# Final RMSNorm scaling split between ScalarE and VectorE, and a new order of the last residual products

**Profile.** How to read it: one execution, slowest core, us unless ns; L and a number is a source line. 1 busy time by engine, 2 the same in 40 slices (tenths; PEclk the granted TensorE clock), 3 DMA queues, 4 the chain that set the end, 5 groups by cost and what they waited for, 6 DMA issues and landing times.

```text
span 1322.2 us, 21660 instructions; the slowest of 8 cores (1315.9 to 1322.2 us)
## 1 busy us (share of the span) xinstructions
PE 1255.1 (95%) x7558; PEld 670.3 (51%) x7558; DVE 765.4 (58%) x1478; ACT 587.5 (44%) x1088; POOL 45.2 (3%) x87
## 2 busy tenths in 40 slices
PE   3299999999999999999999999999999999999995
PEld 0156565555555555555444444554545555554543
DVE  4287856545445454577657657854545445454567
ACT  5349443433333333466443555533333333333474
POOL 0001000000000000000000000000000000000000
PEclk9999999999999999999999999999999999999998
DMA  9999936434243342502000016511303031100024
GB/s 256 193 151 171 152 53 118 92 63 96 52 78 65 64 80 49 96 1 45 20 1 1 1 32 120 105 33 32 59 7 64 1 64 29 36 1 0 1 108 164
DMA packets 23880, 91.08 MB, mean 69 GB/s; under 512 B 2768, under 2 KB 10192, under 8 KB 15696
## 3 DMA queue, kind: packets, MB, share of 16 engines
q0 software_dynamic: 9392, 67.34, 28.7%
q1 hardware_dynamic: 14384, 22.35, 5.6%
HBM read 145.43 MB, written 11.01 MB: 118 GB/s over the span
## 4 chain that ended last, share of the span: by engine, by line
PE 89%; DMA 5%; ACT 2%; DVE 2%; issue 1%; POOL 0%; SPq 0%; DVEq 0%; ACTq 0%; POOLq 0%
PE ps L977 35%; PE ps L951 34%; PE ps L1126 5%; PE ps L1097 4%; PE ps L1213 4%; PE ps L793 2%; DMA ring<-w_pack 2%; PE ps L621 2%; DMA xT_sb<-x_pack 2%; ACT hT_sb L653 1%; PE ps L583 1%; PE ps L1128 1%; DVE xT_sb L1253 1%; DMA arena<-ln_b 1%; PE ps L1179 1%
## 5 line engine op out<-in xcount | busy, mean ns | idle before, releaser
L690 DVE SCALAR_TENSOR_TENSOR xT_sb<-ps,modT,xT_sb 128x512 f32<-128x512 f32 (+3 forms) x728 | 459.0, 638 | 440.5 <-PE ps L977 393.5
L977 PE MATMUL ps<-arena,ring 128*128 128x384 bf16 (+3 forms) x2624 | 521.7, 343 | 0.1
L951 PE MATMUL ps<-hT_sb,ring 128*128 128x384 bf16 (+2 forms) x2592 | 519.7, 345 | 0.0
L957 ACT ACTIVATE arena<-ps 128x384 bf16<-128x384 f32 (+3 forms) x324 | 169.6, 527 | 497.4 <-PE ps L951 497.3
L977 PEld LDWEIGHTS ps<-arena,ring 128*128 128x128 bf16 x2624 | 253.9, 98 | 215.6 <-issue 0.6
L951 PEld LDWEIGHTS ps<-hT_sb,ring 128*128 128x128 bf16 x2592 | 251.2, 98 | 216.2
L959 ACT ACTIVATE arena<-arena 128x384 bf16<-128x384 bf16 (+3 forms) x324 | 180.6, 561 | 28.8 <-ACT arena L957 2.2
L618 ACT ACTIVATE sq<-xT_sb 128x384 bf16<-128x384 f32 (+3 forms) x216 | 105.8, 530 | 72.1 <-DVE xT_sb L690 42.1
L643 DVE TENSOR_TENSOR hT_sb<-xT_sb,rstd 128x768 bf16<-128x768 f32 (+2 forms) x80 | 75.4, 1005 | 38.9 <-ACT rstd L635 38.8
L621 PE MATMUL ps<-sq,ones 128*128 128x384 bf16 (+3 forms) x216 | 49.0, 355 | 23.0 <-ACT sq L618 20.9
L1126 PE MATMUL ps<-ring,hT_sb 128*128 128x512 bf16 x272 | 67.2, 392 | 2.6 <-ACT arena L1102 2.6
(11 more groups left out here) (91 smaller groups left out, 467.6 us busy)
## 6 DMA issues: line engine op xcount, KB each, us to landing
ring<-w_pack POOLq DMA_DIRECT2D x62, 1024.0 KB, 9.0
xT_sb<-x_pack SPq DMA_DIRECT2D x3, 1536.0 KB, 21.6
xT_sb<-x_pack SPq DMA_DIRECT2D x2, 2048.0 KB, 18.9
y_pack<-xT_sb SPq DMA_DIRECT2D x8, 512.0 KB, 2.8
y_pack<-xT_sb SPq DMA_DIRECT2D x8, 384.0 KB, 2.5
ring<-w_pool POOLq DMA_DIRECT2D x1, 1024.0 KB, 24.1
y_pack<-xT_sb SPq DMA_DIRECT2D x4, 256.0 KB, 3.1
arena<-sp_pack POOLq DMA_DIRECT2D x1, 736.0 KB, 23.1
```

The source lines that it names most:

```text
L690: nodes.append(S.op("dve", lambda e: e.scalar_tensor_tensor(out=xs, in0=P_(v)[:, 0:n], scalar=mcol(l, vG, dco), in1=xs, op0=ALU.mult, op1= ...
L951: mms = [(lambda e, dc=dc: e.matmul(P_(v)[:, 0:n], pv(key, 512)[:, dc, fc * 128:(fc + 1) * 128], hT.ap()[:, dc, c0:c0 + n], start=(dc == 0 ...
L957: ev = S.op("act", lambda e: e.activation(out=av, in_=P_(v)[:, 0:n], func=AF.Relu), reads=[(v.key, 0, 1)], writes=ak, cost=c_act(n), vbs=[v])
L977: mms.append((lambda e, fc=fc, av=av: e.matmul(P_(v)[:, 0:w], pv(key, 1024)[:, fc, dco * 128:(dco + 1) * 128], av, start=(fc == 0), stop=( ...
```

**Old kernel.**

| | us |
|---|---|
| median of 3 runs | 1322.47 (1322.31 to 1326.92) |
| profiled execution, its own time | 1323.73 |
| its span, slowest core (core 3) | 1322.2 |
| spans of all cores | 1315.9 to 1322.2 |
| TensorE busy | 1255.1 (95%) |
| VectorE busy | 765.4 (58%) |
| ScalarE busy | 587.5 (44%) |

**Reference program.**

```python
def rms_norm(x, g):
    xf = x.astype(jnp.float32)
    y = xf * lax.rsqrt(jnp.mean(xf * xf, axis=-1, keepdims=True) + EPS)
    return (y * g.astype(jnp.float32)).astype(x.dtype)

def channel_mlp(h, w1, w2):
    a = jax.nn.relu(h @ w1)
    return (a * a) @ w2

# in trunk, DEPTH = 2 layers, D_MODEL = 1024, D_FF = 4096
    for i in range(DEPTH):
        ...                                   # pooling or spatial gating mixer
        h = modulate(x, norm_g[i, 1], sh2, sc2)
        x = x + g2 * channel_mlp(h, mlp_w1[i], mlp_w2[i])
    return rms_norm(x, final_g), ...
```

**Patch.** The scaling by the norm weight and by the inverse root, one VectorE instruction for each block, becomes a scaling by the weight on ScalarE for each block, which doesn't need the inverse root, and a multiplication by the inverse root on VectorE over two blocks at once. The priority of these operations is the modelled clock plus 12 in place of plus 30. For the last group (g == 3) in the last slice, all eight mm2 chains of the group before it (`pend`, group 0) are emitted ahead of the four mm1 chains, in place of being woven between them.

```diff
-                weave(m1, pend)
+                if l == 1 and b == 7 and g == 3:
+                    for f in pend + m1:
+                        f()
+                else:
+                    weave(m1, pend)
...
         for d in range(0, NDC, 2):
-            S.base = S.clk + 30.0
+            S.base = S.clk + 12.0
+            xs2 = xT.ap()[:, d:d + 2, t0:t0 + n]
+            xk2 = XK(t0, t0 + n, [d, d + 1])
             for dc in (d, d + 1):
                 xs = xT.ap()[:, dc, t0:t0 + n]
-                S.op("dve", lambda e, xs=xs, dc=dc: e.scalar_tensor_tensor(out=xs, in0=xs, scalar=vcol(VFG + dc), in1=R, op0=ALU.mult, op1=ALU.mult),
-                     reads=XK(t0, t0 + n, [dc]) + RK + VR, writes=XK(t0, t0 + n, [dc]), cost=c_stt(n))
+                S.op("act", lambda e, xs=xs, dc=dc: e.activation(out=xs, in_=xs, func=AF.Identity, scale=vcol(VFG + dc)),
+                     reads=XK(t0, t0 + n, [dc]) + VR, writes=XK(t0, t0 + n, [dc]), cost=c_act(n))
+            S.op("dve", lambda e, xs2=xs2: e.tensor_tensor(out=xs2, in0=xs2, in1=rb(R, 2), op=ALU.mult),
+                 reads=xk2 + RK, writes=xk2, cost=c_tt(2 * n))
```

**Forecast.** TensorE bounds up to 1305.5 us, then VectorE to 1316.6, then stores until 1322.2. ScalarE's 10.1 us replaces VectorE's 11.1; with 0.5 added, scaling ends 0.5 us earlier: 1322.0 us, range 1318.0 to 1326.5 us.

**Outcome.** Change in run time: +0.16%.

| | before | after |
|---|---|---|
| median of 22 runs, us | 1323.50 | 1325.31 |
| ratio to before (95% interval) | | 1.0016 (1.0009 to 1.0022) |
| profiled execution, its own time, us | 1323.73 | 1324.97 |
| its span, slowest core (core 3 in both), us | 1322.2 | 1323.4 |
| spans of all cores, us | 1315.9 to 1322.2 | 1320.1 to 1323.4 |

The account below looks back on a forecast made before the run.

Parts of the forecast that it names:

- the sum: After 1305.5 us ScalarE has 3.90 + 2.1 + 4.1 = 10.1 us against VectorE's 11.1; adding 0.5, scaling ends 0.5 us earlier.
- All of ScalarE's idle time up to the last residual products, 12.15 us, could be filled at no cost.: From 1262.0 to 1305.5 us, 12.15 us of idle time takes new ScalarE work of 14.2 us, leaving some 2.1 us over.
- The stores follow VectorE's end by a fixed time.: At the kernel's end, unstated in the prediction: stores, lasting until 1322.2 us after VectorE's 1316.6 us, shift with the scaling's end.
- ScalarE's new work was set at 14.2 + 4.1 = 18.3 us.: 48 float32 scalings priced from back-to-back squares: 14.2 us for the first four groups, 2.44 + 1.7 = 4.1 for the last.
- VectorE's multiplications over two blocks cost somewhat less together than its one-block scalings.: In the final scalings, VectorE swaps one-block scalings for half as many two-block multiplications, somewhat cheaper together; no size given.
- The new order may cost TensorE a few tenths.: The last group's products follow directly on its own squared ReLU, which may cost TensorE a few tenths of a microsecond.
- The strongest way to a slower time, scalings that don't overlap, for 5.6 us.: Each ScalarE scaling costs some 0.14 us more; 40 push the last one back 5.6 us, for 1327.6 us.

**Why the prediction was wrong.**

The forecast was 1322.0 us, 0.5 us faster than the 1322.47 us known then; measured was a ratio of 1.0016, some 2 us slower, and in the traces a tail of 64.2 us instead of 61.6 us, from the start of group 4's sum of squares on TensorE to the end of the span (mean of the eight cores; times with a plus sign count from that start). That a change of under 0.5% was expected came true, and 1325.31 us lies inside the range of 1318.0 to 1326.5 us; but the range is wide, and the sum behind it failed in mechanism.

**Main cause.** The 48 scalings put 19.8 us (607.3 - 587.5 us, core 3) on ScalarE in a stretch where it must also form the ReLUs and squares that TensorE waits for. Without these scalings, and with all else of the change in place, the kernel took 0.9988 of the time before (0.9978 to 0.9997); with the scalings and the old order of the products it took 1.0018 (1.0009 to 1.0028); with the new order and the old scaling 0.9992 (0.9983 to 1.0002). The scalings are the cost, with either order; the new order by itself costs nothing that can be measured. The order does decide where the time is lost. With the scalings and the old order VectorE ended 1.8 us later than before and the end followed it by 6.5 us; with the new order VectorE ended 0.6 us later and the end followed by 8.0 us (6.0 us before). That both tails come out at about 64 us thus owes something to chance.

**Point by point.**

- *All of ScalarE's idle time up to the last residual products, 12.15 us, could be filled at no cost.* This is the step that failed. Not all of it was filled: in the same stretches of the changed kernel ScalarE still stood idle for 2.63 us (core 3), for 1.30 us of it because the next square waited for a residual addition. What was left over came on top at the end, where ScalarE had 11.1 us of work and not 10.1 us, and its last scaling ended at +55.7 us in place of the +54.6 us of the sum. And the filling had a price: with ScalarE full, the last square behind the first products of the last group's MLP (mm1) came 4.0 us after TensorE had finished them; with the new order alone it came 1.4 us behind (1298.35 against 1296.99 us). TensorE waited for 2.04 us, and the last of the second products (mm2) ended 3.0 us later (+48.3 against +45.3 us).
- *The stores follow VectorE's end by a fixed time.* The sum carried over the 6.0 us of before without a word, and it became 8.0 us; this step failed too, and it is the larger part of the miss. The outputs became ready in a closer bunch: the last run of 11 stores starts at +50.5 us and VectorE ends at +56.2 us, one store every 0.52 us; before it was 12 stores from +47.2 to +55.6 us, one every 0.70 us. The last store is issued 1.9 to 3.4 us behind VectorE's end (0.4 to 1.3 us before). Without the scalings, where no residual came late, the stores stood as close (0.49 us) and the end followed by 7.8 us; with the scalings and the old order (0.82 us) it followed by 6.5 us. Without three of these stores VectorE ended as late as in the changed kernel, and the tail was 1.4 us shorter. Whether the issue or the transfer of the stores is the limit is not shown.
- *ScalarE's new work was set at 14.2 + 4.1 = 18.3 us.* Measured 19.8 us on core 3 and 19.3 us in the mean of the cores: 1.0 to 1.5 us too little. The price was taken from squares run back to back (0.40 us estimated for 384 elements, 0.49 us for 512). A scaling takes 92 ns more than a square, 603 and 713 ns alone and, in pairs, 1.11/2 = 0.56 us for 384 elements. This term was mis-sized, but it doesn't explain the late end: 7 of the 48 scalings ran ahead of the common point, which the sum had not counted on, so that behind it ScalarE's busy time grew by 17.2 us only (35.3 to 52.4 us), less than the sum's 18.3 us. By this count it ended late because it was idle longer than the sum allowed.
- *VectorE's multiplications over two blocks cost somewhat less together than its one-block scalings.* Right, but small: VectorE's busy time fell from 765.4 to 762.0 us, 3.4 us for 19.8 us on ScalarE.
- *The new order may cost TensorE a few tenths.* With the new order alone TensorE didn't wait at all; with the scalings and the old order it waited for 2.25 us.
- *The strongest way to a slower time, scalings that don't overlap, for 5.6 us.* They do overlap in part: the durations of the 48 scalings add up to 28.1 us, and the busy time grew by 19.8 us. The price was 1.0 to 1.5 us above the sum, not 5.6 us.

As bookkeeping: the forecast of -0.5 us, 1.1 us for VectorE's later end (+56.2 against the sum's +55.1 us) and 2.0 us for the stores (8.0 against 6.0 us) give +2.6 us, which is the tail's 64.2 - 61.6 us.

**Is it the amount or the order?** Both have a part. With the scalings of group 0 held back behind the last square, TensorE's wait fell to 0.24 us and the tail to 62.8 us, still 1.2 us above before; ScalarE then ended with eleven scalings in a row at +56.4 us. So 1.4 us of the tail come from where the scalings stand; that the other 1.2 us would stay in any order is not shown, as this was the only other one run. VectorE ended no earlier with it (+57.0 against +56.2 us): the 1.4 us were won behind it, where the end followed by 5.8 us and not by 8.0 us. That the program's scheduler put the scalings where they stand because its cost model gives a 384-element scaling 0.07 + 384 x 0.00085 = 0.40 us, against 0.60 us measured, is argued, not shown.

**What could have been won.** Little. With the scalings left out altogether VectorE ended 2.7 us earlier than before and the span only 0.8 us, for the end then followed VectorE by 7.8 us.

**What to carry to other kernels.**

Before work moves to an engine "with idle time", look at whom that engine serves: here ScalarE also formed the ReLUs and squares that TensorE needed, and 19.8 us of fill cost TensorE a wait of 2 us. Nor does all idle time fill up: of the 12.15 us before 2.63 us of idle time stayed, 1.30 us of it while the next square waited for its input. At the end of a kernel compare three ends, those of the products, of the scaling and of the stores; to shorten one of them pays only until the next one binds. And price a moved operation by its own form: an activation that reads a scale for each partition took 92 ns more than one that doesn't, and the 48 of them added 1.0 to 1.5 us more than the sum had, where 0.5 us was looked for.

**What the runs showed of the hardware.**

A wait of the same length had two prices. In the changed kernel TensorE waited alike on all cores, but on cores 0, 2 and 3 the granted clock fell to its lower level (1.2 GHz) after the wait, and on the other five it stayed at the full one (2.4 GHz). Windows of core 3, then of core 1 (columns as before; PEclk is the third number from the end):

```profile
1301.40:1303.00 1.60, 1.60 (x10) 1.24 (x11) 1.05 (x2) 1.51 (x4) 0.00 (x0) 0.64 0.77 293
1303.00:1305.00 2.00, 2.00 (x11) 1.39 (x10) 1.68 (x5) 1.77 (x6) 0.00 (x0) 0.50 0.33 121
...
1302.00:1304.50 2.50, 2.50 (x30) 2.29 (x29) 2.50 (x6) 2.27 (x7) 0.00 (x0) 1.00 0.31 115
```

The 61 products behind the wait took 6.78 us on core 3 and 5.27 us on core 1, so the lower clock cost 1.5 us of TensorE's time. Of that only 0.5 us reached VectorE's end: +56.5 us on the three cores and +56.0 us on the five. Which cores are hit isn't fixed: with the scaling split and the old order of the products it was cores 2, 3, 5 and 6, and there the whole of it came through. The 17 products behind the wait, on core 2 and on core 1 of that kernel:

```profile
1295.15 3.54 PE L977 MATMUL ps<-arena,ring 128*128 128x256 bf16 x17 [2.24 <-ACT arena L959]
...
1299.85 2.02 PE L977 MATMUL ps<-arena,ring 128*128 128x256 bf16 x17 [2.25 <-ACT arena L959]
```

VectorE ended at +58.3 us on the four cores and at +56.6 us on the others, and the tail was 65.0 against 62.9 us.

The issue of a store on SP's queue took 372 ns as a rule; the longest one in the last run of stores took 0.50 to 1.45 us before and 1.30 to 1.80 us after, by core. What makes an issue long was not tested.
